# A decoder step on one core: weights, residual and candidates loaded at other places, VectorE's work on a group in other slots

**Profile.** The page is one execution under the profiler, slowest core; times in us unless marked ns, Lnnn a source line. Parts: engine busy times, 40 slices in busy tenths (PEclk is TensorE's granted clock), DMA queues, the critical chain, the costliest instruction groups (busy, mean ns, idle before and its releaser), DMA issues.

```text
span 4596.5 us, 54224 instructions
## 1 busy us (share of the span) xinstructions
PE 3644.0 (79%) x19165; PEld 2765.1 (60%) x19165; DVE 2611.9 (57%) x5605; ACT 2378.4 (52%) x4298; POOL 1436.7 (31%) x1160
## 2 busy tenths in 40 slices
PE   7999799996889988786777877798887666667666
PEld 5666576665666666654555666566675555555555
DVE  3555345135568765634765455498542676756754
ACT  3222111015776454654555466656474566666665
POOL 0000000002333333334444333333342445555554
PEclk9999899998999999897878788899898766666666
DMA  2000222348899899999989998899998999999997
GB/s 78 28 28 28 95 84 83 103 122 316 319 349 372 347 374 351 401 352 365 353 333 386 331 354 289 335 398 398 361 410 316 381 418 421 421 421 421 421 417 316
DMA packets 293641, 1390.13 MB, mean 302 GB/s; under 512 B 35111, under 2 KB 100327, under 8 KB 153093
## 3 DMA queue, kind: packets, MB, share of 16 engines
q0 software_dynamic: 158720, 1143.02, 62.3%
q1 hardware_dynamic: 134669, 243.89, 15.2%
HBM read 1353.22 MB, written 33.95 MB: 302 GB/s over the span
## 4 chain that ended last, share of the span: by engine, by line
PE 39%; DMA 24%; ACT 10%; DVE 10%; issue 3%; POOL 2%; SPq 1%; ACTq 0%; DVEq 0%; POOLq 0%
DMA p_ring<-in_peer_uv,p_idx 13%; PE psum L1998 9%; PE psum L1336 7%; DMA t_w<-in_w_query 4%; PE psum L1415 4%; DVE p_ring L2066 3%; PE psum L1340 3%; DMA group<-in_peer_uv,p_idx 3%; PE psum L956 3%; ACT p_ring L2032 2%; PE psum L1381 2%; PE psum L1858 1%; ACT L2027 1%; DVE group L1568 1%; DMA group<-in_x_all 1%
## 5 line engine op out<-in xcount | busy, mean ns | idle before, releaser
L1998 PE MATMUL psum<-ident,p_ring 128*128 128x128 f32 x6448 | 1082.4, 324 | 523.5 <-ACT p_ring L2032 522.9
L1978 POOL DMA_INDIRECT p_ring<-in_peer_uv,p_idx x806 | 999.0, 1239 | 1440.0 <-PE psum L1998 1378.8
L1998 PEld LDWEIGHTS psum<-ident,p_ring 128*128 128x128 f32 x6448 | 903.0, 168 | 727.3 <-ACT p_ring L2032 659.5
L2066 DVE CUSTOM_DVE_ANT_0 p_ring<-p_ring,p_xn 128x1024 f32<-128x1024 f32 x806 | 978.9, 1219 | 519.2 <-DMA p_ring<-in_peer_uv,p_idx 518.8
L2032 ACT ACTIVATE p_ring<-p_ring,p_act_w 128x1024 f32<-128x1024 f32 x806 | 925.9, 1149 | 26.3
L2027 ACT ACTIVATE p_gl<-p_hid 128x1 f32<-128x1 f32 x1088 | 216.1, 199 | 951.2 <-DVE p_hid L2066 949.5
L1978 POOL DMA_INDIRECT group<-in_peer_uv,p_idx x282 | 363.1, 1288 | 1037.0 <-issue 549.9
L1998 PE MATMUL psum<-ident,group 128*128 128x128 f32 x2256 | 388.4, 330 | 193.1 <-ACT group L2032 193.0
L1998 PEld LDWEIGHTS psum<-ident,group 128*128 128x128 f32 x2256 | 322.9, 172 | 265.0 <-ACT group L2032 247.8
L2066 DVE CUSTOM_DVE_ANT_0 group<-group,p_xn 128x1024 f32<-128x1024 f32 x282 | 342.9, 1220 | 198.8 <-DMA group<-in_peer_uv,p_idx 196.0
L1336 PE MATMUL psum<-group,t_w 128*128 128x384 f32 (+1 forms) x1344 | 444.3, 474 | 10.6 <-DMA t_w<-in_w_conv 10.6
(11 more groups left out here) (320 smaller groups left out, 4469.0 us busy)
## 6 DMA issues: line engine op xcount, KB each, us to landing
t_w<-in_w_merge SPq DMA_DIRECT2D x72, 768.0 KB, 8.1
t_w<-in_w_query SPq DMA_DIRECT2D x48, 576.0 KB, 8.1
group<-in_cache_kT SPq DMA_DIRECT2D x64, 256.0 KB, 6.8
group<-in_cache_v SPq DMA_DIRECT2D x64, 256.0 KB, 3.2
p_ring<-in_peer_uv,p_idx POOLq DMA_INDIRECT x806, 10.5
t_w<-in_w_conv SPq DMA_DIRECT2D x24, 512.0 KB, 7.3
t_w<-in_w_outs SPq DMA_DIRECT2D x24, 512.0 KB, 7.8
t_w<-in_w_fox SPq DMA_DIRECT2D x24, 512.0 KB, 18.9
```

Source lines behind the costliest of these rows:

```text
L1978: pool.indirect_dma_start(row[g], None, io["peer_uv"], bass.IndirectOffsetOnAxis(ap=idx[:, u, c:c + 1], axis=0)).then_inc(row_loaded[g], 16)
L1998: last = pe.matmul(acc[u][:, k * P:(k + 1) * P], row[given[at][0]][:, D + k * P:D + (k + 1) * P], ident[:, :], start=(c == 0 and k % 4 == ...
L2066: dve.tensor_tensor_reduce(out=row[g][:, 0:D], in0=row[g][:, 0:D], in1=xn[:, u, :], scale=1.0, scalar=0.0, op0=ALU.mult, op1=ALU.add, accu ...
```

**Timings so far.**

| | before |
|---|---|
| median of 3 runs | 4577.42 us (4565.6 to 4578.25) |
| the profiled execution, its own time | 4598.22 us |
| its span in the trace | 4596.5 us |
| TensorE busy | 3644.0 us, 79% of the span |
| VectorE busy | 2611.9 us, 57% |
| ScalarE busy | 2378.4 us, 52% |
| GpSimd busy | 1436.7 us, 31% |
| moved by DMA | 1390.13 MB, 1143.02 MB of it by the gathers' queue |

**Computes.**

```python
xn = rmsnorm(x); z = xn @ W_in
y_conv = silu(layernorm(depthwise_conv31(glu(z_conv))))      # 512 channels
y_hgrn = gated_recurrence(z_q, z_f, z_i, z_g)                # 4 heads, state 128 x 128
y_fox  = forgetting_attention(z_q, z_k, z_v, z_af)           # 8 heads x 64, paged cache for the samples
m = sum(sigmoid(G_b @ xn) * (y_b @ W_branch[b]) for b in branches)
h = x + m @ W_out                                            # the residual is x
q = rmsnorm(h) @ peer_wq                                     # 8 heads x 2 halves x 128: 16 blocks
s = q @ keys                                                 # per half top-16, then top-16 of 16 x 16 candidates
hid = rmsnorm(h) . u[eidx]; act = gelu(hid) * softmax(top)   # 128 experts a token
y = final_rmsnorm(h + sum(act * v[eidx]))
```

**Modification.**

- Normalization: the root, the reciprocal, the scaling and the transpose are taken tile by tile as tiles come in, rather than after all nine sums of squares. The first two HGRN weight tiles are loaded in this stage.
- HGRN: its weight tiles live in `groups[0]`; the next head's first two are loaded as soon as the buffers are free (in the fourth turn these are two tiles of zeros), ahead of the loop's store. The stage also loads the attention's first weights (`w_af`, `w_fox`).
- `stage_experts`: a fourth weight buffer, in a free part of a group's space, from the output product on (`stream`); `out_weights` and `query_weights` are due earlier. The residual is loaded into `normed` ahead of merge unit 21, not into `hT` after the last unit. Loads of the conv halo and stores of the conv tails are due at other slots. The candidates' scores are loaded some 6 slots from where they were due, and the selection of tiles 3 and 6 starts with the new ends of the trunks.
- Slots: the merge product on VectorE, the tanh, the copies and the scores of the query blocks are each due one or two slots later beside TensorE's work; the last pieces of an attention head too.

```diff
 # stage_norm, ScalarE (store(t) is the copy of the transposed tile); VectorE's reciprocal goes by tile too
+            for u, n in ((1, 1), (0, 0)):
+                sp.dma_start(keep["w_hgrn"][u], io["w_hgrn"][rows(n), :]).then_inc(w_loaded, 16)
+            sp.wait_ge(w_loaded, 32)
...
-            act.activation(rstd[:, :], ss[:, :], ACT.Sqrt, scale=1.0 / D, bias=keep["eps"][:, 0:1]).then_inc(std, 1)
+                act.wait_ge(sumsq, after(t + 1))
+                act.activation(rstd[:, t:t + 1], ss[:, t:t + 1], ACT.Sqrt, scale=1.0 / D, bias=keep["eps"][:, 0:1]).then_inc(std, 1)
+                if t >= 3:
+                    store(t - 3)
...
 # stage_hgrn, SyncE
+            for dst, src in ((keep["w_af"], io["w_af"]), *((keep["w_fox"][u], io["w_fox"][rows(u), :]) for u in range(3))):
+                sp.dma_start(dst, src).then_inc(early_loaded, 16)
             with sp.Fori(0, 4) as i:
-                for n, u, used, count in ((1, 1, v_z, 3 * i), (0, 0, g_z, 3 * i), (3, 1, f_z, 3 * i + 3), (2, 0, q_z, 3 * i + 3)):
-                    sp.wait_ge(used, after(count))
-                    sp.dma_start(w[u][:, :], io["w_hgrn"][rows(4 * i + n), :]).then_inc(w_loaded[u], 16)
+                for n, u, used in ((3, 1, f_z), (2, 0, q_z)):
+                    sp.wait_ge(used, after(3 * i + 3))
+                    sp.dma_start(w[u], io["w_hgrn"][rows(4 * i + n), :]).then_inc(w_in[u], 16)
                 sp.wait_ge(dss, after(i))
                 sp.dma_start(s_old[:, :, :], io["state_hgrn"][rows(i), :, :]).then_inc(s_loaded, 16)
+                for n, u, used in ((5, 1, v_z), (4, 0, g_z)):
+                    sp.wait_ge(used, after(3 * i + 3))
+                    sp.dma_start(w[u], io["w_hgrn"][rows(4 * i + n), :]).then_inc(w_in[u], 16)
...
 # stage_experts
+def stream():
+    free, given, uses, last = [0, 1, 2], [], {}, {}
+    for g in range(3):
+        for il in range(BASES[g] - FIRST[g], 56):
+            if il == 32:
+                free, last[3] = [3] + free, None
+            x = free.pop(0)
+            uses[x] = uses.get(x, 0) + 1
+            given.append((x, uses[x], last.get(x)))
+            last[x] = len(given) - 1
+            free.append(x)
+        free.remove(3)
+    return given
...
-            if k >= 3:
-                released(sp, k - 3)
-            sp.dma_start(wst[k % 3][:, 0:width], src).then_inc(w_loaded[k % 3], 16)
+            x, _, before = chunks[k]
+            g = sum(k >= b for b in BASES[1:])
+            if before is not None:
+                released(sp, before)
+            elif x == 3 and g == 0:
+                sp.wait_ge(fv_z, after(4))
+            elif x == 3:
+                sp.wait_ge(var_ps, after(g + 1))
+            sp.dma_start(buffer(k)[:, 0:width], src).then_inc(w_loaded[x], 16)
...
+                    if unit.n == 21:
+                        yield unit.slot - 8
+                        sp.wait_ge(nrm_ok, after(g + 1))
...
+                        for j, t, n in plan.tiles:
+                            sp.dma_start(normed[g][0:n, :, j * P:(j + 1) * P],
+                                         io["x_all"][t * P:t * P + n, :].rearrange("p (k n) -> p k n", k=KD)).then_inc(x_loaded, 16)
...
-            for cc in range(2):
-                yield from out_weights(cc, plan.out - 8)
-            yield plan.out - 1
-            sp.wait_ge(v_z, after(28 * (g + 1)))
-            for j, t, n in plan.tiles:
-                sp.dma_start(h_of(g, j, n),
-                             io["x_all"][t * P:t * P + n, :].rearrange("p (k n) -> p k n", k=KD)).then_inc(x_loaded, 16)
-            for cc in range(2, 8):
-                yield from out_weights(cc, plan.out + plan.out_step * (cc - 1))
-            for c in range(2):
-                yield from query_weights(c, plan.out + plan.out_step * (c + 7))
+            for cc in range(3):
+                yield from out_weights(cc, plan.out - 8 + 2 * cc)
+            for cc in range(3, 8):
+                yield from out_weights(cc, plan.out + plan.out_step * (cc - 2))
+            for c in range(3):
+                yield from query_weights(c, plan.out + plan.out_step * (c + 6))
...
-                if c + 2 < 16:
-                    yield from query_weights(c + 2, plan.query + plan.query_step * (c + 1))
-                yield plan.query + plan.query_step * c + 10
+                if 0 < c < 14:
+                    yield from query_weights(c + 2, plan.query + plan.query_step * (c - 1) + 3)
+                yield plan.query + plan.query_step * c + 12
...
 # slots: scores on TensorE 6 -> 7, copy of the scores 8 -> 10, copy of the query block 5 -> 6, tanh + 1 -> + 2
-                yield unit.slot + unit.step + 2
+                yield unit.slot + unit.step + 3
...
-                yield choose_at(t, 12)
+                yield choose_at(t, 14) - 6 + (t not in CHOOSE and t > 1)
...
-CHOOSE = {3: PLAN1.end - 253, 6: PLANS[2].end - 637}
+CHOOSE = {3: PLAN1.end - 250, 6: PLANS[2].end - 634}
```

More of the change, by code:

```diff
@@ L107, in stage_norm @@
         pt = [m.bank(f"n_pt{u}", 2) for u in range(4)]
-        x_loaded = [m.sem(f"n_x_loaded{t}") for t in range(NT)]
+        x_loaded, w_loaded = [m.sem(f"n_x_loaded{t}") for t in range(NT)], m.sem("n_w_loaded")
         consts, sumsq, std, recip, scaled, turned, stored = (
@@ L120, in _, with store @@
                     sp.dma_start(keep["eps"][:, :], io["c_eps"]).then_inc(consts, 16)
+            for u, n in ((1, 1), (0, 0)):
+                sp.dma_start(keep["w_hgrn"][u], io["w_hgrn"][rows(n), :]).then_inc(w_loaded, 16)
+            sp.wait_ge(w_loaded, 32)
         @block.scalar
         def _(act):
+            def store(t):
+                act.wait_ge(turned, after(t + 1))
+                n = P if t < 8 else NS
+                act.activation(keep["xT"][t // 3][:, :, t % 3 * P:t % 3 * P + n], pt[t % 4][:, :].rearrange("p (k t) -> p k t", k=KD)[:, :, 0:n],
+                               ACT.Copy).then_inc(stored, 1)
             for t in range(NT):
@@ L129, in _ @@
                 act.activation(junk[:, t % 2, :], x_in[:, t, :], ACT.Square, accum_out=ss[:, t:t + 1]).then_inc(sumsq, 1)
-            act.wait_ge(consts, after(48))
-            act.wait_ge(sumsq, after(NT))
-            act.activation(rstd[:, :], ss[:, :], ACT.Sqrt, scale=1.0 / D, bias=keep["eps"][:, 0:1]).then_inc(std, 1)
[L133 to L137, removed]
+                if t == 0:
+                    act.wait_ge(consts, after(48))
+                act.wait_ge(sumsq, after(t + 1))
+                act.activation(rstd[:, t:t + 1], ss[:, t:t + 1], ACT.Sqrt, scale=1.0 / D, bias=keep["eps"][:, 0:1]).then_inc(std, 1)
+                if t >= 3:
+                    store(t - 3)
+            for t in range(NT - 3, NT):
+                store(t)
         @block.vector
         def _(dve):
-            dve.wait_ge(std, after(1))
-            dve.reciprocal(rstd[:, :], rstd[:, :]).then_inc(recip, 1)
-            dve.wait_ge(recip, after(1))
+            dve.wait_ge(consts, after(48))
             for t in range(NT):
+                dve.wait_ge(std, after(t + 1))
+                dve.reciprocal(rstd[:, t:t + 1], rstd[:, t:t + 1]).then_inc(recip, 1)
+                dve.wait_ge(recip, after(t + 1))
                 if t >= 3:
@@ L170, in stage_hgrn @@
         m = Place(nc, ctx, keep["psum"])
-        w = [m.sb(f"h_w{u}", [P, KD * P]) for u in range(2)]
+        w = keep["w_hgrn"]
         q, k, b = m.sb("h_q", [P, T]), m.sb("h_k", [P, T]), m.sb("h_b", [P, T])
@@ L190, in stage_hgrn @@
         p_turn, p_o, p_ds = pz[2], pz[3], pz[4:6]
-        w_loaded = [m.sem(f"h_w{u}_loaded") for u in range(2)]
+        w_in, early_loaded = [m.sem(f"h_w{u}_in") for u in range(2)], m.sem("h_early_loaded")
         (consts, pool_done, s_loaded, q_z, f_z, g_z, v_z, q_ok, f_ok, g_ok, v_ok, k_ok, fm_ok, lf_ok, b_ok, eb_ok, kd_sub, kd_exp,
@@ L227, in _ @@
             sp.wait_ge(out_ok, after(16 * 8))
+            sp.wait_ge(early_loaded, 16 * 4)
+            for u in range(2):
+                sp.wait_ge(w_in[u], after(32 * 4))
         @block.gpsimd
@@ L556, in __init__ @@
         self.query = self.norm + 16
-        self.end = self.query + 16 * query + 12
+        self.end = self.query + 16 * query + 13
     def add(self, kind, n, step):
@@ L746, in stage_experts @@
         row_loaded = [m.sem(f"p_row_loaded{n}") for n in range(PLACES)]
-        w_loaded = [m.sem(f"t_w_loaded{u}") for u in range(3)]
-        (x_loaded, s_loaded, h_loaded, halo_loaded) = (m.sem("p_" + x + "_loaded") for x in "x s h halo".split())
+        w_loaded = [m.sem(f"t_w_loaded{u}") for u in range(4)]
+        (x_loaded, s_loaded, h_loaded) = (m.sem("p_" + x + "_loaded") for x in "x s h".split())
+        halo_loaded = [m.sem(f"p_halo{u}_loaded") for u in range(2)]
         xnb_loaded = [m.sem(f"p_xnb_loaded{u}") for u in range(2)]
@@ L780, in chunk_loaded, with buffer @@
         def chunk_loaded(eng, k):
-            eng.wait_ge(w_loaded[k % 3], 16 * (k // 3 + 1))
```

(51 more changed lines are left out.)

34 lines of the change are left out of this document (19 added, 15 removed).

**After the run.** Change in run time: -1.1%.

| | before | changed |
|---|---|---|
| median | 4571.95 us (4 runs, 4565.6 to 4578.25) | 4525.44 us (4 runs, 4504.2 to 4539.51) |
| the profiled execution, its own time | 4598.22 us | 4518.03 us |
| its span in the trace | 4596.5 us | 4516.0 us |

The ratio is 0.9894, with a 95% interval of 0.9859 to 0.9929: 1.1% faster, 46.5 us by the medians, where 155 us were forecast.

A forecast was written before the change was run, and what follows sets the result against it. Limits: TensorE's chain ahead of the gathers, the engines' order of trunk work between slots beside them, transfers at 408 GB/s in the tail. Terms of 55 + 65 + 35 = 155 us gave 4422 us, between 4355 and 4495.

The forecast's parts named there:

- 55 us ahead of the gathers: Ahead of the gathers: three TensorE waits (normalization's first scaled tile, HGRN weights, first attention weight), 62.7 us, give back 55 us.
- 65 us for query weights and residual beside them: Gather part: of 91.8 us of waits, TensorE's for query weights and VectorE's for the residual, 65 us become time.
- 35 us for later slots: Longer stretches of the gather part: other VectorE and ScalarE slots remove waits for TensorE's products, 35 us at most.
- a fourth buffer and earlier loads would hide the waits for query weights: Gather part: these should hide TensorE's 63.9 us for query weights and VectorE's 27.9 us for the residual, 91.8 us.
- The residual's part: Gather part: VectorE's one wait of 27.9 us for the residual, to be hidden, within the 65 us counted.
- The bound by transfers: Two stretches with the query-weight and residual waits: 653 us, 566 us at the tail's 408 GB/s; at most 87 us back.
- The rival of the forecast: Gather part: new slots delay candidates' selection and lengthen TensorE's loop, so gathers start late; 4600 us, chance of slower 0.03.

**Why the prediction missed: the gain ahead of the gathers came at half its size, and the query loads stayed behind the stores.**

The change made the kernel 46.5 us faster by the medians, from 4571.95 to 4525.44 us (ratio 0.9894, 0.9859 to 0.9929). The direction was forecast, the size was not: 155 us were counted, as 55 us ahead of the gathers, 65 us for query weights and residual beside them, and 35 us for later slots.

**The main cause of the gain is the part ahead of the gathers.** With the new normalization and HGRN stages alone the kernel took 4544.26 us beside 4572.75 us, 28.5 us less (ratio 0.9943, 0.9919 to 0.9966), more than half of the whole gain by these medians, and in the traces the first gathered slot begins 33.2 us earlier with them, 34.8 us with the whole change.

**The 55 us counted there were oversized.** They were three waits of TensorE, 62.7 us, added up with a small discount; in the two traces 33.6 us of waits stand in the same places, so 29.1 us went. The 20.1 us before the first attention product, read as a wait for its weight, hid another wait: with the weight loaded a stage earlier TensorE still stands for 16.2 us, now put down to its own sequencer, at the hand-over between two stages. A wait is named after the last thing that ended; the next thing under it is only seen when the first has gone. Of the 22.3 us before the first transpose of the normalization some 7 us were won, as the transposes now wait for one tile after another: the last ends at 33.7 us in the trace before and at 26.9 us now. (The HGRN products begin behind it, at 43.3 and 30.5 us, so the normalization is over well ahead of the 62 us that the reading of the trace before gave it.) The HGRN waits for weights, 20.3 us, did go, but for 3.6 us at the first one that GpSimd now ends.

**The step that failed most is that a fourth buffer and earlier loads would hide the waits for query weights.** TensorE's wait for them beside the gathers was 63.9 us before and is 70.2 us now, with 5.1 us more in the new buffer. SyncE issues the loads in program order, and each, from the fourth on, stood behind the store of another block's scores, which waits for ScalarE's copy of these; in one such stretch of 205 us SyncE was held by those copies for 165.8 us, and each load was issued within 0.1 us of the end of a store's issue. In the kernel before it was the same, 169.7 of 220 us. In neither stretch does the trace show SyncE waiting for a buffer: one was free, and the load into it had not been issued. The Trainium skill says the same of where such a wait sits, in "DMA: Bandwidth & Descriptors", section "Anatomy of one DMA — SWDGE (gpsimd) path": DMA engines do not wait on semaphores, the wait is on the sequencer that issues, before dispatch. This trace agrees for SyncE, by the 165.8 us. Moving only these loads ahead of the stores took the changed kernel from 4525.44 to 4480.81 us (ratio to the kernel before 0.9799, 0.9753 to 0.9846), with the wait for query weights, in all four buffers, down from 75.3 to 40.0 us and the DMA engines' share in the two query stretches up from 0.90 to 0.96 and 0.98. So of the 65 us that were counted for query weights and residual some 45 us were there to be won, and the change doesn't collect them. What stays of the wait is mostly one long wait in each of the two groups of tokens, 14.6 and 19.4 us, for a load that SyncE took 19.99 and 10.09 us to issue. The diff showed it: in the loop a load comes after the preceding block's wait for the copied scores, whatever slot it is said to be due at.

**The residual's part brought nothing that the runs can tell from noise.** VectorE's waits of 27.9 and 20.2 us for it went (only the first had been counted), but with the residual's new place added to the kernel with the new first stages the ratio was 0.9940 (0.9919 to 0.9961) beside 0.9943. In the traces of these two, 45 us of waits for the residual went, and 66 us of others came: TensorE's for merge weights (17 us, 15.1 of them at loads that SyncE issues right behind the residual's), for query weights (13 us more) and VectorE's for gathers (36 us more). That the ones came because the others went is argued from SyncE's order, and shown by no run.

**The later slots' term, 35 us, brought nothing either.** With the slots put back the changed kernel took 4518.48 us, ratio 0.9895 (0.9863 to 0.9926). The slots did shorten ScalarE's and VectorE's waits for TensorE's products, but the time didn't follow: for the query products, the merge values and the gates together they are 305.4 us in the changed kernel with the slots put back and 267.1 us with the later ones (277.1 us in the kernel before). And the largest of them hung on the late loads: with these moved ahead of the stores, ScalarE's wait for the query products fell from 130.3 to 40.2 us.

**The bound by transfers, at most 87 us to be won in the query stretches, was not what held the gain back.** With half the bytes in each gathered slot, the kernel before took 4108.60 us and the changed one 4072.05 us, 36.5 us apart, about what the parts ahead of the gathers save; had full transfers hidden the gain, it would have grown. Beside the trunks the stretch fell by a twelfth only, 2515 to 2306 us. But the transfers do take part: with halved bytes TensorE's wait for query weights was 3.8 us in the kernel before and 8.1 us in the changed one, in the same program order and with SyncE held in front of the stores as before (148.4 of 163 us), as the median load landed 5.9 us after its issue in place of 9.4. So the late issue and the slow landing made that wait together, and the order was the part that could be changed.

What stays open are some 20 us: the ratio is 0.9940 with the new first stages and the residual, and 0.9894 with the whole change. Putting the slots back gave no sign of them; the earlier loads of the output product's weights and of the first query chunks, the fourth buffer, the conv halo and the start of the selection were not tried one by one, and the intervals overlap. Nor was the new order of loads tried with three buffers. The rival of the forecast, a slower kernel by a later selection, did not come about: the kernel is faster, and VectorE's wait for loaded candidates was 22.2 us before and 20.0 us after in the gather part.

**What to carry to other kernels.**

A load that is to be early must be early in the program of the engine that issues it: before counting on another buffer, read who holds that queue, and look for a wait for something else in front of the load. That the queue stands still is no cost by itself, as with halved bytes. A wait that ends in a load is two things, when it was issued and how long it took to land; the queue's own instructions in order of time tell them apart. And waits of one engine that are added up as gains should first be asked what stands under them: a hand-over, the next load in the same queue, or the gathers.

**What the runs showed of the hardware that was not expected.**

Issuing a load is not always short on SyncE: the loads of query chunks took 0.33 us in the median, but one of them held SyncE for 19.99 us, and the store behind it went out only then (the kernel with the loads moved ahead of the stores, instructions of SyncE in order of time). The load of the same chunk in group 2 took 10.09 us, and a store of normalized rows ahead of it 19.89 us; what makes an issue long is not shown.

```profile
1871.05 19.99 SPq L869 DMA_DIRECT2D group<-in_w_query  x1
1891.08 2.28 SPq L1355 DMA_DIRECT2D s_scratch<-t_tmp  x1
```

TensorE's mean granted clock rose where transfers were halved. Over the gathers alone at the end it was 0.65 in the kernel before, with TensorE busy 658.51 of 996 us, and 0.90 with half the bytes, with TensorE busy for the same share of the time (483.93 of 733 us), as this window of the kernel before with halved bytes shows (columns as in the windows above); why is not shown:

```profile
3369.00:4102.00 733.00, 483.93 (x3190) 388.43 (x3188) 627.84 (x1409) 635.08 (x1202) 502.08 (x382) 0.90 0.83 287
```
